# Gated DeltaNet solve: level products as 64-row quadrant products on half-width tiles, Z built by VectorE

## What was changed

In levels one and two, what the diagonal 64x64 halves of each head need is kept on half-width tiles: `Zc` (128 x 8 x 64, on the upper half of `Yn`) has block row p's own 64 columns, `Tc` (on the lower half of `Tm`) the turned halves. Each product of a level becomes two 64-row products, one from partitions 0 to 63 into PSUM partitions 0 to 63, the other from 64 to 127 into 64 to 127. The moving operand has 32 columns where it had 64, the weights 64x64 where they were 128x128. The transposes load 64 columns of weights where they loaded 128. ScalarE copies each turned half head group with two instructions (64x256 each) where it was one of 128x512. `Zc` is made by four VectorE instructions; ScalarE's four are gone. VectorE's mask and add act on 128x128 instead of 128x256. After level two VectorE copies both halves into the diagonal quarters of `Zm`; one off-diagonal quarter is set to zero once, ahead of the chunks, and the other is written by level three as before. Level three keeps its shapes.

```diff
--- before.py
+++ after.py
@@ -312,6 +312,8 @@
             rq2 = sb("rq2", [P, H])
             X = Yn
             w = Tm
+            Zc = Yn[:, :, C // 2:C]
+            Tc = Tm[:, :, 0:C // 2]
             smT = Kd[0:32, 0:4, :].rearrange("p a n -> p (a n)")
             head_rows = Zm[0:FH, :, :]
 
@@ -344,6 +346,7 @@
         h_plain = stg[:, :, :].rearrange("p a (k n) -> p (a k) n", n=OWN)
         cum = qbd[0:FH, 0:T // P, :].rearrange("h a n -> h (a n)")
         tri32 = own_neg[:, LINE:2 * LINE]
+        own64 = own_neg[:, NB:NB + NB // 2]
 
         ps = ctx.enter_context(nc.psum_tensor("ps", [P, 8, 512], F32))
 
@@ -407,9 +410,8 @@
         Lc_step = sem("Lc_step")
         rows_made = sem("rows_made")
         fs_step = sem("fs_step")
-        W_done = sem("W_done")
-        Z_left = sem("Z_left")
-        Z_right = sem("Z_right")
+        Z_made = sem("Z_made")
+        Z_whole = sem("Z_whole")
         eye_ready = sem("eye_ready")
         row_step = sem("row_step")
         gm_ready = sem("gm_ready")
@@ -613,14 +615,17 @@
         def half(t, q):
             return t[:, 4 * q:4 * q + 4, :]
 
-        def half_Y(q):
-            return Yn[:, 4 * q:4 * q + 4, 0:C // 2]
+        def half_Y(q, n):
+            return Yn[:, 4 * q:4 * q + 4, 0:n]
 
         def banks(b, n=1):
             return ps[:, b:b + n, :]
 
         def half_bank(b):
             return ps[:, b, 0:256].rearrange("p (h c) -> p h c", h=4)
+
+        def quarter_bank(b):
+            return ps[:, b, 0:128].rearrange("p (h c) -> p h c", h=4)
 
         def odd(t, n):
             if len(t.shape) == 3:
@@ -1024,22 +1029,18 @@
                         act.activation(nat[UP, 1, s * T:(s + 1) * T], ps[rows, 6, :], ACT.Silu)\
                             .then_inc(gates_ready, 1)
                 serve(c, 3)
-                act.wait_ge(W_done, c + 1)
-                for b in range(NB // 2, NB):
-                    act.activation(Zm[:, :, b * BS:(b + 1) * BS], Wb[:, :, :], ACT.Copy,
-                                   scale=own_neg[:, b:b + 1]).then_inc(Z_right, 1)
                 for n in range(2):
                     for a in range(2):
                         act.wait_ge(T_turned, c * 6 + 2 * n + a + 1)
-                        act.activation(half(Tm, a), bank4(4 + a), ACT.Copy).then_inc(T_ready, 1)
+                        for rows in (LO, UP):
+                            act.activation(half(Tc, a)[rows], bank4(4 + a)[LO, :, rows], ACT.Copy).then_inc(T_ready, 1)
                     serve(c, 4 + 2 * n, 5 + 2 * n)
                 for a in range(2):
                     act.wait_ge(T_turned, c * 6 + 4 + a + 1)
-                    act.activation(half(Tm, a)[0:64, :, 0:64], bank4(4 + a)[0:64, :, 0:64], ACT.Copy)\
-                        .then_inc(T_ready, 1)
+                    act.activation(half(Tc, a)[LO], half_bank(4 + a)[LO], ACT.Copy).then_inc(T_ready, 1)
                 for a in range(2):
                     act.wait_ge(Y_done, c * 6 + 4 + a + 1)
-                    act.activation(half_Y(a)[0:64], half_bank(2 + a)[0:64], ACT.Copy, scale=-1.0)\
+                    act.activation(half_Y(a, C // 2)[LO], half_bank(2 + a)[LO], ACT.Copy, scale=-1.0)\
                         .then_inc(Y_ready, 1)
                 serve(c, 8)
                 for a in range(2):
@@ -1237,11 +1238,15 @@
                     dve.memset(qbd[:, :, :], 0.0).then_inc(qbd_zero, 1)
                 if i == DECAY_AT:
                     dve.memset(S[:, :, :], 0.0).then_inc(eye_ready, 1)
-                    dve.wait_ge(eye_ready, 2)
+                    dve.memset(Zm[UP, :, 0:C // 2], 0.0).then_inc(eye_ready, 1)
                     dve.wait_ge(consts_ready, 25)
                     dve.tensor_reduce(tri32, tri_neg[:, :].rearrange("p (q j) -> p j q", q=4), AX.X, ALU.add)\
                         .then_inc(eye_ready, 1)
-                    dve.wait_ge(eye_ready, 3)
+                    dve.tensor_tensor(blk_neg[:, :, 0:P // 4], blk_neg[:, :, 0:P // 4], blk_neg[:, :, P // 4:P // 2],
+                                      ALU.add).then_inc(eye_ready, 1)
+                    dve.tensor_tensor(own64, own_neg[:, 0:NB // 2], own_neg[:, NB // 2:NB], ALU.add)\
+                        .then_inc(eye_ready, 1)
+                    dve.wait_ge(eye_ready, 6)
 
             own_turns(len(phase1) - 1)
             dve.wait_ge(gexp_ready, 1)
@@ -1367,29 +1372,33 @@
                             dve.tensor_tensor(half(qk, a), bank4(a), half(E, a), ALU.mult).then_inc(qk_ready, 1)
                     serve_row(c, row)
                 dve.wait_ge(fs_step, step0 + STEPS)
-                dve.sem_inc(W_done, 1)
                 for b in range(NB // 2):
-                    dve.tensor_scalar(Zm[:, :, b * BS:(b + 1) * BS], Wb[:, :, :], own_neg[:, b:b + 1], None, ALU.mult)\
-                        .then_inc(Z_left, 1)
+                    dve.tensor_scalar(Zc[:, :, b * BS:(b + 1) * BS], Wb[:, :, :], own64[:, b:b + 1], None, ALU.mult)\
+                        .then_inc(Z_made, 1)
 
                 for n in range(2):
                     v = n + 3
                     for a in range(2):
                         dve.wait_ge(Y_done, c * 6 + 2 * n + a + 1)
-                        dve.tensor_tensor(half_Y(a), half_bank(2 + a), blk_neg[:, n:n + 1, :]
-                                          .broadcast_to([P, 4, C // 2]), ALU.mult).then_inc(Y_ready, 1)
+                        dve.tensor_tensor(half_Y(a, C // 4), quarter_bank(2 + a), blk_neg[:, n:n + 1, 0:C // 4]
+                                          .broadcast_to([P, 4, C // 4]), ALU.mult).then_inc(Y_ready, 1)
                     serve(c, 4 + 2 * n)
                     for a in range(2):
                         dve.wait_ge(Zd_done, c * 6 + 2 * n + a + 1)
-                        z = odd(half(Zm, a), v)
-                        dve.tensor_tensor(z, z, half_bank(a).rearrange("p h (r s) -> p h r s", s=2 << v),
+                        z = odd(half(Zc, a), v)
+                        dve.tensor_tensor(z, z, quarter_bank(a).rearrange("p h (r s) -> p h r s", s=2 << v),
                                           ALU.add).then_inc(Zd_added, 1)
+                    if n == 1:
+                        dve.wait_ge(Zd_added, c * 4 + 4)
+                        for rows in (LO, UP):
+                            copy(Zm[rows, :, rows], Zc[rows, :, :]).then_inc(Z_whole, 1)
                     serve(c, 5 + 2 * n)
                 serve(c, 8, 9)
 
                 dve.wait_ge(Vb_ready, c * 2 + 2)
                 dve.wait_ge(row_step, c * 3 + 3)
                 dve.wait_ge(Zd_done, c * 6 + 6)
+                dve.wait_ge(Z_whole, 2 * c + 2)
                 for h in range(H):
                     dve.wait_ge(ks_done, c * 2 + h // 4 + 1)
                     dve.scalar_tensor_tensor(out=X[:, h, :], in0=bank4(h // 4)[:, h % 4, :],
@@ -1771,39 +1780,43 @@
                         pe.wait_ge(qk_ready, a + 1)
                         per_head(a, lambda h, n: turn(bank4(2 + a)[:, h, :], qk[:, n, :]), qk_turned)
                 fill(c, 3)
-                pe.wait_ge(Z_left, c * (NB // 2) + NB // 2)
-                pe.wait_ge(Z_right, c * (NB // 2) + NB // 2)
+                pe.wait_ge(Z_made, (c + 1) * (NB // 2))
+
+                def both(do):
+
+                    return [do(rows) for rows in (LO, UP)][-1]
+
                 for a in range(2):
-                    per_head(a, lambda h, n: turn(bank4(4 + a)[:, h, :], Zm[:, n, :]), T_turned)
+                    per_head(a, lambda h, n: turn(bank4(4 + a)[LO, h, :], Zc[:, n, :]), T_turned)
 
                 for n in range(2):
                     v = n + 3
                     for a in range(2):
                         if n == 0 and c == LAST:
                             pe.wait_ge(qkT_ready, a + 1)
-                        per_head(a, lambda h, m: mm(odd_like(half_bank(2 + a)[:, h, :], v), L[:, m, :],
-                                                    odd(Zm[:, m, :], v)), Y_done)
+                        per_head(a, lambda h, m: both(lambda rows: mm(
+                            odd_like(quarter_bank(2 + a)[rows, h, :], v), L[rows, m, rows], odd(Zc[rows, m, :], v))),
+                            Y_done)
                     fill(c, 4 + 2 * n)
                     for a in range(2):
                         pe.wait_ge(Y_ready, c * 6 + 2 * n + a + 1)
-                        pe.wait_ge(T_ready, c * 6 + 2 * n + a + 1)
-                        per_head(a, lambda h, m: mm(half_bank(a)[:, h, :], Tm[:, m, :], Yn[:, m, 0:C // 2]), Zd_done)
+                        pe.wait_ge(T_ready, c * 10 + 4 * n + 2 * a + 2)
+                        per_head(a, lambda h, m: both(lambda rows: mm(
+                            quarter_bank(a)[rows, h, :], Tc[rows, m, :], Yn[rows, m, 0:C // 4])), Zd_done)
                     fill(c, 5 + 2 * n)
                     for a in range(2):
                         pe.wait_ge(Zd_added, c * 4 + 2 * n + a + 1)
                         if n == 0:
```

(13 more changed lines are left out.)

## What the kernel has to compute

```python
h = rms_norm(x); p = h @ w_in                 # q/k/v/z/alpha/beta, FoX q/k/v/f/o, merge gates
# gated delta rule, per head and chunk
diff = gc[..., :, None] - gc[..., None, :]
decay = where(tri, exp(diff), 0)
lower = where(strict, einsum('cd,sd->cs', kb, k) * decay, 0)
a_mat = lower + eye(c)
rhs = concat([vb, kb * exp(gc)], -1)
sol = triangular_solve(a_mat, rhs, lower=True, unit_diagonal=True)   # <- the solve
u, w = sol[..., :dv], sol[..., dv:]
def step(state, inp):
    v_new = u_n - w_n @ state
    o = (q_n * exp(gc_n)) @ state + qk_n @ v_new
    state = state * exp(g_last) + k_dec.T @ v_new
# then: gated norm of o, forgetting attention of 16 heads, sigmoid merge, w_out,
# x = x + mixer; x = x + swiglu(rms_norm(x)); out = rms_norm(x)
```

## Where the time went without the edit

| what | us |
|---|---|
| time before, median of 2 runs (lowest, highest) | 525.38 (521.72, 529.03) |
| the profiled execution's own time | 528.36 |
| its span on the slowest core (core 5) | 526.6 |
| spans of the eight cores | 514.3 to 526.6 |
| PE busy / share | 481.7 / 91% |
| DVE busy / share | 252.5 / 48% |
| ACT busy / share | 183.1 / 35% |
| POOL busy / share | 131.2 / 25% |
| share of the chain that ended last: PE / DVE / ACT | 73% / 8% / 1% |
| granted TensorE clock, slowest core / the others | 0.948 / 0.957 to 0.965 |

### Its profile

One profiled execution on the slowest core, in us unless ns is written; L12 is line 12 of the kernel. 1 busy time (PEld: TensorE's weight loads), 2 busy tenths in 40 slices (PEclk: granted clock), 3 DMA queues, 4 the chain that ended last, 5 costly groups with the idle time before them and its releaser, 6 DMA issues.

```text
span 526.6 us, 7390 instructions; the slowest of 8 cores (514.3 to 526.6 us)
## 1 busy us (share of the span) xinstructions
PE 481.7 (91%) x2833; PEld 361.0 (69%) x2833; DVE 252.5 (48%) x674; ACT 183.1 (35%) x306; POOL 131.2 (25%) x102
## 2 busy tenths in 40 slices
PE   0789999999977999999799998999998988999974
PEld 0678778888857999998668886797745742343321
DVE  1754556688697831378022587113795241100311
ACT  4537556566664242432412412114323340000200
POOL 5511214444664531136310142001130010000000
PEclk9989999999998999999959999559999999999998
DMA  8694225657843131232300700991899599999992
GB/s 209 148 251 127 83 75 155 155 156 189 215 122 95 51 111 41 72 129 81 80 1 1 205 37 21 308 297 57 267 322 374 219 274 328 327 328 339 324 384 86
DMA packets 62628, 92.72 MB, mean 176 GB/s; under 512 B 5505, under 2 KB 46578, under 8 KB 62594
## 3 DMA queue, kind: packets, MB, share of 16 engines
q1 hardware_dynamic: 62594, 92.26, 57.9%
HBM read 91.99 MB, written 0.26 MB: 175 GB/s over the span
## 4 chain that ended last, share of the span: by engine, by line
PE 73%; issue 11%; DVE 8%; SPq 3%; DMA 2%; ACT 1%; POOL 1%; POOLq 0%; DVEq 0%; ACTq 0%
PE ps L1525 24%; PE ps L1567 15%; PE ps L1543 11%; PE ps L1882 5%; PE ps L1496 4%; PE ps L1704 4%; PE ps L1664 2%; PE ps L1674 2%; PE ps L1612 1%; DMA alog<-in_a_log 1%; PE ps L1683 1%; PE ps L1513 1%; DMA raw<-in_w_in 1%; PE ps L1665 1%; SPq L712 1%
## 5 line engine op out<-in xcount | busy, mean ns | idle before, releaser
L770 POOL TENSOR_TENSOR w_lo<-raw,w_hi 128x1024 fp32r<-128x1024 f32 x22 | 54.9, 2496 | 73.6 <-ACT w_hi L879 73.6
L1525 PE MATMUL ps<-hl,w_hi 128*128 128x512 f32 x224 | 69.4, 391 | 1.0 <-DVE hl L1134 1.0
L1543 PE MATMUL ps<-w_hi,hl 128*128 128x256 f32 x280 | 52.8, 288 | 0.0
L1158 DVE SCALAR_TENSOR_TENSOR cv<-ps,prm,cv 128x511 f32<-128x511 f32 (+5 forms) x72 | 43.9, 614 | 16.4 <-ACT cv L910 14.3
L1525 PE MATMUL ps<-hl,ext_hi 128*128 128x512 f32 x160 | 49.7, 392 | 0.0
L1525 PEld LDWEIGHTS ps<-hl,w_hi 128*128 128x128 f32 x224 | 41.6, 188 | 10.5 <-issue 1.2
L1543 PEld LDWEIGHTS ps<-w_hi,hl 128*128 128x128 f32 x280 | 44.1, 192 | 0.5 <-issue 0.5
L1525 PE MATMUL ps<-hl,w_lo 128*128 128x512 f32 x112 | 43.7, 390 | 0.0
L1543 PE MATMUL ps<-w_lo,hl 128*128 128x256 f32 x140 | 39.9, 285 | 0.0
L879 ACT ACTIVATE w_hi<-raw 128x1024 fp32r<-128x1024 f32 x25 | 26.4, 1057 | 26.1 <-PE ps L1543 14.9
L1525 PEld LDWEIGHTS ps<-hl,ext_hi 128*128 128x128 f32 x160 | 29.5, 188 | 5.9
(11 more groups left out here) (349 smaller groups left out, 941.7 us busy)
## 6 DMA issues: line engine op xcount, KB each, us to landing
raw<-in_w_in SPq DMA_DIRECT2D x40, 512.0 KB, 5.2
raw_ext<-in_w_in SPq DMA_DIRECT2D x12, 512.0 KB, 6.0
raw_late<-in_w_in SPq DMA_DIRECT2D x8, 512.0 KB, 9.9
raw_head<-in_w_in SPq DMA_DIRECT2D x7, 512.0 KB, 5.2
kv<-in_w_branch_a SPq DMA_DIRECT2D x5, 512.0 KB, 9.8
raw_late<-in_w_gate SPq DMA_DIRECT2D x5, 512.0 KB, 16.0
raw_late<-in_w_up SPq DMA_DIRECT2D x5, 512.0 KB, 17.0
kv<-in_w_down SPq DMA_DIRECT2D x5, 512.0 KB, 17.3
```

The costliest lines, as they stand in the source:

```text
L770: pool.tensor_tensor(split_of(n, 1), raw_of(n), split_of(n, 0), ALU.subtract)\
L1158: last = dve.scalar_tensor_tensor(out=cv[:, u % 2, tap:n], in0=src[:, 0:n - tap], scalar=prm[:, col:col + 1], in1=cv[:, u % 2, tap:n], op0 ...
L1525: last = pe.matmul(ps[:, bank, :], slot(b, wl, k * P, P), hl[:, k, xl, :], start=(k, n) == (0, 0), stop=(k, n) == (KT - 1, 2))
L1543: last = pe.matmul(dst(at), hl[:, k, xl, t * P:(t + 1) * P], slot(first + s, wl, n * WIDE, WIDE), start=(s, n, m) == (0, 0, 0) and at % 2 ...
```

## On the chip

The kernel now needs 4.1% less time.

| | before | changed |
|---|---|---|
| median of all runs, us | 530.04 (10 runs) | 503.64 (13 runs) |
| lowest, us | 521.31 | 502.15 |
| spans of the eight cores in the profiled run, us | 514.3 to 526.6 | 493.5 to 501.9 |
| granted TensorE clock of the cores, mean over the span | 0.948 to 0.965 | 0.978 to 0.984 |
| PE busy, us (matmul instructions) | 481.7 (2833) | 456.8 (3089) |

The ratio is 0.9588, with a 95% interval of 0.9535 to 0.9641: 4.1% faster, about 22 us. Some runs of either kernel are longer because one die shows a lower clock; the ratio leaves these out, the medians in the table do not.

What follows compares the result with a forecast made beforehand. TensorE was taken to bound chunks 0 to 2, a dependent chain the last. Terms summed to 16 to 17 us with full quadrant overlap, 3 to 4 without; weighed, 12 us off: 513 us, range 505 to 523.

Steps and rivals of the forecast that it cites:

- Opposite quadrants run side by side, 1.1 us a group.: In each product group of a level, 32 matmuls on opposite 64x64 quadrants overlap, taking about 1.1 us instead of 1.90.
- 0.8 us less a group, 3.2 us a chunk.: Overlapping quadrant products save 0.8 us in each of four product groups a chunk, 3.2 us a chunk.
- Transposes with half the weight columns, 0.4 us twice a chunk.: Transposes in the levels, loading half the weight columns, save about 0.4 us twice a chunk.
- 1.3 us off each level of the last chunk.: In the last chunk, shorter products, masks and adds take 1.3 us off each of two levels.
- With VectorE alone Z ends 0.4 us sooner, in each chunk.: TensorE's wait for Z, 1.76 us in the last chunk, ends 0.4 us sooner in each chunk without ScalarE's four pieces.
- One or two more where the clock was granted at half.: Beyond 12 us in three chunks, savings are one or two us more where TensorE's clock was granted at half.
- Full overlap: Case over all chunks where the two quadrants' products run fully side by side: 16 to 17 us saved together.
- no overlap: Case where 32 quadrant matmuls need 1.9 to 2.0 us, the products give nothing, and 3 to 4 us remain.

## Afterwards

### Why the prediction was right in direction, and low by about 10 us

**Main cause of the measured outcome.** The change takes away an idle stretch of 2.9 us of TensorE in chunk 1, after which all eight cores ran 17 to 27 us at half the clock (1.2 GHz in place of 2.4); on core 6 chunk 1 went from 78.3 to 62.0 us, 16.3 of the 23.7 us that the core gained. With VectorE building all of Z, and every product left as it was, chunk 1 took 64.2 us and the two cores without another long stretch of lower clock ended 14 us earlier. With the products changed and half of Z given back to ScalarE, the kernel took 519.8 us, 16 more than the changed one. And with the old late Z but extra products filling the wait, chunk 1 took 67.3 us: about 3 of the 14 us are the wait, 11 are the clock behind it. The smaller products add 9.4 us on core 6 (502.9 to 493.5; 10.7 without the later start of chunk 0).

**"Opposite quadrants run side by side, 1.1 us a group."** Right. A group of 32 matmuls takes 1.12 us, where 16 full ones took 1.90, and the trace shows the two quadrants' matmuls starting 6 ns apart, pairs every 58 ns. With four heads of one quadrant put ahead of four of the other, a group took 1.43 us. The evidence was in the profile of before: two matmuls into opposite column halves already shared a slot of 0.43 us. The Trainium skill, "TensorE: Matmul & The Clock Gate", in its part on packing small matmuls, says that matmuls on different tiles of the array run at the same time with about 4 ns between starts; the trace shows them side by side, 6 ns apart.

**"0.8 us less a group, 3.2 us a chunk."** Too high. The busy time fell by 0.78 us, but from a group's start to the next filler product it went from 1.70 to 1.05 us, 0.65 less, and the last full matmul ahead of a group is now followed after 0.20 to 0.21 us, where it was 0.11 to 0.12. About 0.55 us a group is left, 2.2 us a chunk. Chunk 0, in which the clock stayed at full speed in both kernels once the chunk had begun, fell by 2.1 us.

**"Transposes with half the weight columns, 0.4 us twice a chunk."** Wrong. A group of eight takes 1.04 us as before, one start every 109 ns; they still move 128 columns of the identity. The cheaper transposes of the kernel before (0.63 us for eight) had 64 rows and 64 moving columns as well as fewer weight columns, and the prediction credited the weight columns alone.

**"1.3 us off each level of the last chunk."** Right in kind, a little low: 4.69 to 3.12 us, 1.6 off. With the shorter wait for Z the last chunk took 3.5 us less.

**"With VectorE alone Z ends 0.4 us sooner, in each chunk."** This is the step that failed: it priced the wait for Z at 0.4 us, and in chunk 1 it was worth 2.9 us and, with the clock behind it, 14. In the last chunk it held (1.76 to 1.22 us). It was worked out from the last chunk, where ScalarE's 1.28 us of work stood against VectorE's 0.87, and carried over to chunks that weren't looked at. In chunk 1 ScalarE's four pieces were late for another reason: they stood in its queue behind a copy of TensorE's last filler product and a weight split of 1.05 us. The data they read had been ready for 9 us. The list of TensorE's waits had this in its first lines (6.6 us in three waits, the longest 2.9), and one look at the longest would have shown it.

**"One or two more where the clock was granted at half."** Wrong by 10 us. The prediction took the stretch of half clock as given and asked only what the shorter products save in it. It did not ask what TensorE did just before: it was idle for 2.9 us, for the very operation that the change moves. Removing the wait removed the stretch, on all eight cores.

**The sum.** Full overlap was put at 16 to 17 us, and chances of no overlap brought that to 12. (The 16 to 17 count the 0.4 us for Z once; "in each chunk" would give 17.2 to 18.2.) Measured on core 6: 2.1 us in chunk 0, 16.3 in chunk 1, 3.5 in chunk 2, 3.5 in the last chunk, less 1.5 for a later start of chunk 0 and 0.2 at the end. The overlap came true in full, and still the smaller products gave 9.4 us: that the result is only 10 us off the forecast is in part luck, as terms that were too high and one that was left out partly offset each other.

**A cost left out.** The prediction put the setup ahead of the chunks at nothing. The VectorE instructions that it adds stand before an add that TensorE waits for; TensorE then ran 3.4 or 6.8 us at half the clock on all eight cores (three of eight before), and chunk 0 began 2.2 us later on the mean. Over all profiled executions the clock fell at that place on 28 of 32 cores with this setup and on 4 of 24 without it.

**What stays open.** Idle time of TensorE comes first at every half-clock stretch of the four chunks, but its length doesn't settle whether the clock falls, or for how long. In chunk 1 a wait of 2.9 us brought it on eight cores of eight, one of 2.2 us on five, one of 2.8 us (put into the changed kernel) on three; with no wait there, or 0.2 us, it fell on none, in four kernels. Waits of 1.9 us in chunk 2 brought a long fall on one core or on four, one of 2.0 us in the last chunk on five. What else counts wasn't tried. Nor does anything here show why, in four of the profiled executions, two cores (0 and 1, 2 and 3, or 4 and 5) ran at 0.81 for most of the last 75 to 120 us. Since the time is that of the slowest core, one core of eight is enough to lose the 10 us or so.

### What to carry to other kernels

Before pricing a change in a stretch of half clock, look at what TensorE waited for just ahead of it: here a wait of 2.9 us was worth 3 us by itself and 14 with the clock behind it, and moving one small operation out of a queue that stands behind TensorE's own output removed both. Filling only the worst wait moved the loss to the next one on four cores of eight, so all waits of that kind have to be looked at, those that the change's own setup adds included. Small products gain from pairing opposite quadrants (32 in 1.12 us for 16 in 1.90), but count the time from the last full product to the next one. Halving the weight columns alone gave nothing for transposes (1.04 us for eight either way).

### What the runs showed of the hardware that was not expected

- A 64-row, 64-column matmul of these float32 products starts every 58 ns whether 32 or 64 columns move; what used the slot in these runs was a partner in the other quadrant.
- The partner need not be the next instruction: in runs of eight instructions, part of one quadrant's run overlapped the other's, 1.43 us a group, against 1.12 when alternating.
- Going from 128-row to 64-row products and back cost 0.09 us on the way in (0.20 to 0.21 us to the next start in place of 0.11 to 0.12) and 0.07 on the way out (0.15 in place of 0.08). Of the 0.78 us of busy time saved in a group, about 0.55 was left.
- The same kernel with the same wait of 2.2 us kept full clock on three cores (chunk 1 in 64.4 us) and lost 9 to 17 us to half clock on the five others (73.5 to 81.4 us).
- A short fall of the clock came behind small waits: on core 6 of the changed kernel TensorE waited 1.04 and 0.44 us ahead of chunk 0, and 3.4 us at half clock followed; in the kernel before it waited 0.66 us there on that core, and the clock did not fall.
